# The attention blocks of a hybrid encoder layer: from eight written-out blocks to a loop, with another split of VectorE's work

## The chip, the cores and the metric

The kernel runs on one core of a Trainium2 chip. The metric is device time in microseconds (us) of one execution. A core has TensorE (PE in the profile; PEld are its weight loads), VectorE (DVE), ScalarE (ACT), GpSimd (POOL) and SyncE (SP). All of them run their own instruction streams and meet only at semaphores; SP and POOL here mostly issue DMA transfers.

## What is computed

One encoder layer for 1024 tokens of width 2048: a combined input projection, three groups of heads (A: gated DeltaNet; B: windowed attention; C: attention into 256 memory tokens), and an output projection. The change touches the stage of groups B and C alone. Cut to that:

```
def windowed_gqa_with_sink(q, k, v, sink):        # group B: 8 query heads of 64, 2 key heads
    kw, vw = band(k), band(v)                     # block n sees key blocks n-1, n, n+1 (384 keys)
    s = einsum('bnqhgd,bnkhd->bnhgqk', qb, kw) * (d ** -0.5)
    s = where(mask, s, -inf)                      # |i - j| <= 128
    m = maximum(max(s, axis=-1), sink_l)
    p = exp(s - m)
    p = p / (sum(p, axis=-1) + exp(sink_l - m))
    o = einsum('bnhgqk,bnkhd->bnqhgd', p, vw)
def memory_cross_attention(q, k, v):              # group C: 4 heads of 128, 256 keys
    p = softmax(einsum('bshd,bmhd->bhsm', q, k) * (d ** -0.5))
    return einsum('bhsm,bmhd->bshd', p, v)
# both outputs are multiplied by silu(z), their gate from the projection
```

## The kernel before

The program runs five stages, one after another, with all engines meeting between them: projection (names pr_), gates (gt_), DeltaNet (dl_), attention (at_), output projection (ou_). The attention stage first prepares keys, values and norms, and then works through eight blocks of 128 queries (`BLK`, `h`). A block has five units `u`: units 0 to 3 hold two heads of group B each, one per key head, with 384 keys; unit 4 (`LAST`) holds the four heads of group C with 256 keys each.

Each engine has its instructions in an order written out by hand:

- PE: `scores` (L1561 for B, L1566 for C) two units ahead, then `transposes` of the normalised probabilities (L1580, L1585), `rotate` for the next block's rotary queries (L1546), and `values`, the product with the value rows (L1594 for B, L1601 for C).
- DVE: `maxima` one unit ahead: one fused operation per head (L1438) scales the scores in PSUM, adds the window mask, writes them to `sm` and gives the row maximum; then two small ones (L1443, L1446). `probabilities` adds the sink term, takes the reciprocal and scales the two rows of probabilities (L1460 to L1466; for unit 4 L1469 and L1473). `queries` (L1422 to L1429) makes the next block's queries. `results` (L1482) multiplies the output by its gate, once for B and once for C.
- ACT: `exps` (L1350, L1357), one unit ahead, and `take_t`, the copies of the transposed probabilities out of PSUM (L1370, L1373).
- SP: loads of `q_in` (L1285, L1286) and `z_in` (L1289, L1290) for the coming blocks, and stores of both results (L1295, L1298), all in one queue.
- POOL: three memsets at the stage's start, and nothing in the blocks.

The values and results of block `h - 1` stand in unit 0 of block `h`; only those of the last block stand behind its slot. `rotate` and `queries` for block `h + 1` stand in unit 1 of block `h`. There is one pair of result buffers and one PSUM bank (`po`) for both products, so the second product of `values` waits for the first result. All eight blocks are written out: `blocks` is a loop of the program that writes the kernel and leaves no loop on the chip. The DeltaNet stage has the other form: `heads` writes out heads 0 and 1, puts heads 2 to 5 into a loop on the chip of two passes with two heads each, and writes out heads 6 and 7. In such a loop, semaphore values and addresses that depend on the block are made by register instructions.

The scores use keys and queries of 64 features. Key head 0 and its query head lie in partitions 0 to 63, key head 1 and its query head in 64 to 127, so L1561 issues two matmuls of 64 rows each, into two PSUM banks.

## Time and profile before

| what | us |
|---|---|
| median of 3 runs (lowest, highest) | 2458.05 (2452.92, 2459.77) |
| the profiled execution, its own time | 2452.92 |
| its span in the trace | 2451.3 |
| PE busy | 2186.9 (89% of the span) |
| DVE busy | 1117.8 (46%) |
| ACT busy | 658.4 (27%) |
| POOL busy | 379.4 (15%) |

The attention stage lies between 1840 and 2079 us of the span; its blocks begin at 1900 us. Busy shares over the whole span mix five stages with different limits, so the stage has to be read by itself. A row of the timeline gives start, length, engine, line and operation, and in brackets how long the engine had been idle and for what. A row of the groups gives line, operation, count, busy time in us and mean in ns, and behind the second bar the idle time just before. A matmul on 32-bit data shows as two records.

### The profile page before, as it was taken

To read this page: it belongs to the slowest core of one execution; us is meant where nothing else is said; L and a number is where in the kernel's file an instruction comes from. 1 tells how busy PE (TensorE), PEld (TensorE's weight loads), DVE (VectorE), ACT (ScalarE), POOL (GpSimd) and SP (SyncE) were. 2 spreads that over 40 slices of the span, in tenths; PEclk is the share of its full clock that TensorE was granted. 3 is DMA by queue.
4 is the path that set the end of the run, shared out by engine and by line. 5 is a ranking of instruction groups with operands and counts; after the bars stand their busy time and mean duration, and the time that the engine had idled before them with its cause. 6 is when DMAs were issued, how large, how long until landed. Compare 5 with 4: busy or idle time off the path is not lost. (4 is left out here: it accounts for less than half of the span.)

```text
span 2451.3 us, 29437 instructions
## 1 busy us (share of the span) xinstructions
PE 2186.9 (89%) x11392; PEld 1818.5 (74%) x11392; DVE 1117.8 (46%) x1874; ACT 658.4 (27%) x1000; POOL 379.4 (15%) x227
## 2 busy tenths in 40 slices
PE   6999999999999999999537999899985776899998
PEld 6788888888888888888426887788874443688887
DVE  7754335434344111221146777566652775522222
ACT  5511111111111011110034544444322554411111
POOL 4300000000000000000046565465500000000000
PEclk9999999999999999999768999999995999899999
DMA  6421222112122221221121222122005221743432
GB/s 225 163 104 52 77 77 77 65 63 82 72 77 77 77 69 59 77 77 52 38 82 59 78 78 78 62 78 78 18 13 172 61 78 53 273 155 137 155 137 86
DMA packets 81227, 219.94 MB, mean 90 GB/s; under 512 B 7489, under 2 KB 33217, under 8 KB 76913
## 3 DMA queue, kind: packets, MB, share of 16 engines
q1 hardware_dynamic: 71584, 183.55, 22.1%
q0 software_dynamic: 9552, 35.19, 3.7%
q8 instruction: 57, 0.93, 0.2%
q14 instruction: 34, 0.27, 0.0%
HBM read 174.02 MB, written 44.70 MB: 89 GB/s over the span
## 5 line engine op out<-in xcount | busy, mean ns | idle before, releaser
L73 PE MATMUL pr_acc<-x_hi,pr_w_lo 128*128 128x512 f32 (+1 forms) x1760 | 675.8, 384 | 26.1 <-DVE pr_w_lo L386 23.5
L74 PE MATMUL pr_acc<-x_lo,pr_w_hi 128*128 128x512 f32 (+1 forms) x1760 | 674.3, 383 | 0.0
L75 PE MATMUL pr_acc<-x_hi,pr_w_hi 128*128 128x512 f32 (+1 forms) x1760 | 674.2, 383 | 0.0
L73 PEld LDWEIGHTS pr_acc<-x_hi,pr_w_lo 128*128 128x128 f32 x1760 | 334.2, 190 | 91.4 <-issue 18.3
L74 PEld LDWEIGHTS pr_acc<-x_lo,pr_w_hi 128*128 128x128 f32 x1760 | 334.4, 190 | 63.6 <-issue 0.2
L75 PEld LDWEIGHTS pr_acc<-x_hi,pr_w_hi 128*128 128x128 f32 x1760 | 334.3, 190 | 63.7
L314 ACT ACTIVATE pr_w_hi<-pr_w_raw 128x1024 fp32r<-128x1024 f32 x118 | 124.8, 1059 | 758.0 <-PE pr_acc L75 739.3
L464 DVE TENSOR_TENSOR pr_padded<-pr_acc,pr_rstd 128x512 f32<-128x512 f32 x80 | 55.2, 692 | 501.5 <-PE pr_acc L75 501.4
L73 PE MATMUL ou_acc<-ou_w_hi,ou_m_lo 128*128 128x512 f32 x512 | 200.2, 391 | 18.0 <-DVE ou_w_lo L1721 18.0
L75 PE MATMUL ou_acc<-ou_w_hi,ou_m_hi 128*128 128x512 f32 x512 | 199.9, 390 | 0.0
L74 PE MATMUL ou_acc<-ou_w_lo,ou_m_hi 128*128 128x512 f32 x512 | 199.9, 390 | 0.0
L233 POOL DMA_DIRECT2D proj_scratch<-pr_res x51 | 27.2, 534 | 1076.6 <-DVE pr_res L485 850.3
L1721 DVE TENSOR_TENSOR ou_w_lo<-ou_w_raw,ou_w_hi 128x2048 fp32r<-128x2048 f32 x32 | 73.3, 2292 | 199.3 <-ACT ou_w_hi L1688 199.3
L386 DVE TENSOR_TENSOR pr_w_lo<-pr_w_raw,pr_w_hi 128x1024 fp32r<-128x1024 f32 x118 | 147.8, 1288 | 0.3
L1688 ACT ACTIVATE ou_w_hi<-ou_w_raw 128x2048 fp32r<-128x2048 f32 x32 | 61.3, 1916 | 260.8 <-PE ou_acc L75 255.4
L1097 PE MATMUL dl_ring<-dl_wt,dl_mt 128*128 128x128 f32 x768 | 106.8, 289 | 24.7 <-POOL dl_mt L869 15.7
L73 PEld LDWEIGHTS ou_acc<-ou_w_hi,ou_m_lo 128*128 128x128 f32 x512 | 96.7, 189 | 38.2 <-ACT ou_m_hi L1693 18.2
L476 DVE SCALAR_TENSOR_TENSOR pr_conv<-pr_padded,pr_head_taps,pr_conv 128x1024 f32<-128x1024 f32 x96 | 123.3, 1285 | 3.4
L1097 PEld LDWEIGHTS dl_ring<-dl_wt,dl_mt 128*128 128x128 f32 x768 | 96.1, 198 | 36.6 <-DVE dl_wt L937 24.5
L1103 PE MATMUL dl_ring<-dl_dt,dl_wt 128*128 128x128 f32 x768 | 100.5, 286 | 17.5 <-DVE dl_wt L929 17.5
L1103 PEld LDWEIGHTS dl_ring<-dl_dt,dl_wt 128*128 128x128 f32 x768 | 96.6, 200 | 26.1 <-DVE dl_wt L929 18.8
L74 PEld LDWEIGHTS ou_acc<-ou_w_lo,ou_m_hi 128*128 128x128 f32 x512 | 96.7, 189 | 20.2
(217 smaller groups left out, 2640.6 us busy)
## 6 DMA issues: line engine op xcount, KB each, us to landing
pr_w_raw<-in_w_in SPq DMA_DIRECT2D x118, 512.0 KB, 4.6
ou_w_raw<-in_w_out SPq DMA_DIRECT2D x32, 1024.0 KB, 4.8
proj_scratch<-pr_res POOLq DMA_DIRECT2D x51, 512.0 KB, 4.3
dl_qk<-proj_scratch SPq DMA_DIRECT2D x8, 1024.0 KB, 5.0
dl_grow<-gate_rows SPq DMA_DIRECT2D x8, 1024.0 KB, 7.1
dl_brow<-gate_rows SPq DMA_DIRECT2D x8, 1024.0 KB, 9.9
ou_x_in<-in_x SPq DMA_DIRECT2D x8, 1024.0 KB, 7.2
out<-ou_res POOLq DMA_DIRECT2D x8, 1024.0 KB, 4.7
```

Of the source, the lines that this page charges most:

```text
L73: pe.matmul(out, w_lo, x_hi, start=first, stop=False)
L74: pe.matmul(out, w_hi, x_lo, start=False, stop=False)
L75: return pe.matmul(out, w_hi, x_hi, start=False, stop=last)
L233: pool.dma_start(proj[bass.ds(first + j, 1)].rearrange("a p n -> p (a n)"), res[:, j % 2]).then_inc(s_st, 16)
L314: return act.activation(w_hi[:, b], w_raw[:, b], ACT.Copy).then_inc(s_hi, 1)
L386: dve.tensor_tensor(w_lo[:, b], w_raw[:, b], w_hi[:, b].bitcast(F32), ALU.subtract).then_inc(s_lo, 1)
L464: dve.tensor_tensor(body[:, bass.ts(h, HALF)], acc[:, bank + h], rstd[:, bass.ts(h, HALF)], ALU.mult).then_inc(s_taken, 1)
L476: dve.scalar_tensor_tensor(conv[:], src, w, conv[:], ALU.mult, ALU.add).then_inc(s_tap, 1)
L1097: last = pe.matmul(ring[:, b, bass.ts(i, P)], mt[:, 2 * b + i], d[:, 2 * b + i], start=True, stop=True)
L1103: last = pe.matmul(as_blocks(ring[:, b, bass.ts(i, P)], LEVELS[level]), zz[:, 2 * b + i], left_d(parity, 2 * b + i, 1, level), start=True, ...
L1688: act.activation(w_hi[:, q % 2], w_raw[:, q % 2], ACT.Copy).then_inc(w_h, 1)
L1721: dve.tensor_tensor(w_lo[:, q % 2], w_raw[:, q % 2], w_hi[:, q % 2].bitcast(F32), ALU.subtract).then_inc(w_l, 1)
```

## The change

Seven things change, all in the attention stage.

1. The blocks get the form of `heads`: blocks 0 and 1 written out, blocks 2 to 5 in a loop on the chip with two passes of two blocks, blocks 6 and 7 written out, on all five engines.
2. The fused operation becomes three: one scale-and-mask per head (L1443 of the new kernel) and one reduction for both heads (L1446), which the next small operation waits for.
3. `values` and `results` of block `h` stand at the end of block `h`, not in unit 0 of the next.
4. `rotate` and `queries` for block `h + 1` stand in unit 0, not in unit 1.
5. `k_pad` has two copies, each with the other key head's partitions zero, and the scores are two matmuls of 128 rows, one after the other on the same rows of the array.
6. GpSimd copies each block's window of value rows into `v_win`, which the product with the values reads, since a loop needs it at an address of its own; and GpSimd issues the stores of the results.
7. SP's loads of `q_in` now also wait for the results of two blocks before.

```diff
-        k_pad = n.sb("k_pad", [P, SEQ + 2 * P])
+        k_pad = n.sb("k_pad", [P, 2, SEQ + 2 * P])
         v_rows = n.sb("v_rows", [P, BLK + 2, P])
+        v_win = n.sb("v_win", [P, 2, 3, P])
...
-        LOWEST = -3e38
-
-        def blocks(slot):
-
-            for h in range(BLK):
-                slot(h, h % 2, h < BLK - 1, 0 if h == 0 else 2 if h == BLK - 1 else 1)
+
+        def blocks(eng, slot):
+
+            slot(0, 0, True, 0)
+            slot(1, 1, True, 1)
+            with eng.Fori(1, BLK // 2 - 1) as i:
+                slot(i * 2, 0, True, 1)
+                slot(i * 2 + 1, 1, True, 1)
+            slot(BLK - 2, 0, True, 1)
+            slot(BLK - 1, 1, False, 2)
 
         def after(h, k):
 
-            return h >= k
+            return not isinstance(h, int) or h >= k
 
...
                     sp.wait_ge(b_mem, h - 1)
+                    sp.wait_ge(b_res, h * 2 - 2)
                 sp.dma_start(q_in[:, parity, 0:4], proj_block(T_BQ, h)).then_inc(l_q, 16)
                 sp.dma_start(q_in[:, parity, 4:8], proj_block(T_CQ, h)).then_inc(l_q, 16)
-                if after(h, 2):
-                    sp.wait_ge(b_res, h * 2 - 2)
                 sp.dma_start(z_in[:, parity, 0:4], proj_block(T_BZ, h)).then_inc(l_z, 16)
                 sp.dma_start(z_in[:, parity, 4:8], proj_block(T_CZ, h)).then_inc(l_z, 16)
 
             load(0, 0)
-            def store(h):
-                sp.wait_ge(b_res, h * 2 + 1)
-                sp.dma_start(mixed[A_HEADS:A_HEADS + 4, :, bass.ds(h * P, P)].rearrange("a p n -> p a n"),
-                             out_b[:]).then_inc(st_b, 16)
-                sp.wait_ge(b_res, h * 2 + 2)
-                sp.dma_start(mixed[A_HEADS + 4:A_HEADS + 8, :, bass.ds(h * P, P)].rearrange("a p n -> p a n"),
-                             out_c[:]).then_inc(st_c, 16)
-
-            def slot(h, parity, more, w):
-                if more:
-                    load(h + 1, 1 - parity)
-                if h > 0:
-                    store(h - 1)
-
-            blocks(slot)
-            store(BLK - 1)
-            sp.wait_ge(st_b, 16 * BLK)
-            sp.wait_ge(st_c, 16 * BLK)
+            blocks(sp, lambda h, parity, more, w: load(h + 1, 1 - parity) if more else None)
...
+            pool.wait_ge(k_vd, 2)
+            pool.wait_ge(p_zero, 3)
+
+            def slot(h, parity, more, w):
+
+                if after(h, 2):
+                    pool.wait_ge(b_o, h * 2 - 2)
+                pool.tensor_copy(v_win[:, parity], v_rows[:, bass.ds(h, 3)]).then_inc(b_win, 1)
+                pool.wait_ge(b_res, h * 2 + 1)
+                pool.dma_start(mixed[A_HEADS:A_HEADS + 4, :, bass.ds(h * P, P)].rearrange("a p n -> p a n"),
+                               out_b[:]).then_inc(st_b, 16)
+                pool.wait_ge(b_res, h * 2 + 2)
+                pool.dma_start(mixed[A_HEADS + 4:A_HEADS + 8, :, bass.ds(h * P, P)].rearrange("a p n -> p a n"),
+                               out_c[:]).then_inc(st_c, 16)
+
+            blocks(pool, slot)
+            pool.wait_ge(st_b, 16 * BLK)
+            pool.wait_ge(st_c, 16 * BLK)
...
-                        dve.tensor_tensor_reduce(sm[:, odd, i], ps[:, odd, i, 0:W], window[:, which],
-                                                 rq[:, h, 2 * u + i:2 * u + i + 1], LOWEST, ALU.add, ALU.max,
-                                                 mx[:, odd, i:i + 1]).then_inc(b_a, 1)
+                        dve.scalar_tensor_tensor(sm[:, odd, i], ps[:, odd, i, 0:W], rq[:, bass.ds(h, 1), 2 * u + i],
+                                                 window[:, which], ALU.mult, ALU.add).then_inc(b_a, 1)
                     dve.wait_ge(b_a, h * 8 + (2 * u + 2))
+                    dve.tensor_reduce(mx[:, odd, 0:2], sm[:, odd], AX_X, ALU.max).then_inc(b_m, 1)
+                    dve.wait_ge(b_m, h * 6 + (u + 1))
...
                     probabilities(h, u, (parity + u) % 2)
-                    if h > 0 and u == 0:
-                        results(h - 1, 1 - parity, 0)
-                        results(h - 1, 1 - parity, 1)
-                    if more and u == 1:
+                    if more and u == 0:
                         queries(h + 1, 1 - parity)
+                results(h, parity, 0)
+                results(h, parity, 1)
 
             def NEXT_WINDOW(h):
-                return 2 if h == BLK - 2 else 1
+                return 2 if isinstance(h, int) and h == BLK - 2 else 1
 
             queries(0, 0)
             maxima(0, 0, 0, 0)
-            blocks(slot)
-            results(BLK - 1, 1, 0)
-            results(BLK - 1, 1, 1)
+            blocks(dve, slot)
...
                     for g in range(2):
-                        rows = slice(64 * g, 64 * g + 64)
-                        last = pe.matmul(ps[:, odd, g, 0:W], q_rope[rows, parity, u], k_pad[rows, bass.ds(h * P, W)],
+                        last = pe.matmul(ps[:, odd, g, 0:W], q_rope[:, parity, u], k_pad[:, g, bass.ds(h * P, W)],
...
             def values(h, parity):
                 pe.wait_ge(b_td, h * 10 + 8)
+                pe.wait_ge(b_win, h + 1)
...
-                        last = pe.matmul(po[64 * g:64 * g + 64, :], v_rows[:, h + kc, 64 * g:64 * g + 64],
+                        last = pe.matmul(po[64 * g:64 * g + 64, :], v_win[:, parity, kc, 64 * g:64 * g + 64],
...
-                    if h > 0 and u == 0:
-                        values(h - 1, 1 - parity)
                     transposes(h, u, (parity + u) % 2)
-                    if more and u == 1:
+                    if more and u == 0:
                         rotate(h + 1, 1 - parity)
+                values(h, parity)
...
-            values(BLK - 1, 1)
+            blocks(pe, slot)
```

In the two listings that follow, a row is a line, an operation, its output and inputs by the program's names, and a size; "x2" counts equal rows in a row. First VectorE, from the end of a block's unit 4 into the next block's queries. Before (`at_sm,at_mx` is the fused operation, the row with `at_mx` alone the read of its maximum; `at_out_b` and `at_out_c` are the results of the block before):

```order
L1473 TENSOR_SCALAR at_prob<-at_prob,at_rsum 128x256 x4
L1438 ISA at_sm,at_mx<-at_ps,at_window,at_rq 128x384
L1438 ISA at_mx 128x1
L1438 ISA at_sm,at_mx<-at_ps,at_window,at_rq 128x384
L1438 ISA at_mx 128x1
L1443 SCALAR_TENSOR_TENSOR at_negm<-at_mx,at_nsink 128x2
L1446 TENSOR_TENSOR at_diff<-at_negm,at_nsink 128x2
L1460 TENSOR_TENSOR at_rsum<-at_rsum,at_sinks 128x2
L1462 RECIPROCAL at_rsum<-at_rsum 128x2
L1466 TENSOR_SCALAR at_prob<-at_prob,at_rsum 128x384 x2
L1482 SCALAR_TENSOR_TENSOR at_out_b<-at_po,at_z_in 128x512
L1482 SCALAR_TENSOR_TENSOR at_out_c<-at_po,at_z_in 128x512
```

Now, from the end of block 1 into the loop:

```order
L1479 TENSOR_SCALAR at_prob<-at_prob,at_rsum 128x256 x4
L1488 SCALAR_TENSOR_TENSOR at_out_b<-at_po,at_z_in 128x512
L1488 SCALAR_TENSOR_TENSOR at_out_c<-at_po,at_z_in 128x512
L1255 UNCONDITIONAL_BRANCH
L1255 ISA
L1439 REGISTER_ALU
L1440 REGISTER_ALU
L1443 ISA
L1443 SCALAR_TENSOR_TENSOR at_sm<-at_ps,at_rq,at_window 128x384
L1443 ISA
L1443 SCALAR_TENSOR_TENSOR at_sm<-at_ps,at_rq,at_window 128x384
L1445 ISA
```

The two results stand right behind the four scalings of unit 4, with no unit's work between them; a branch into the loop and register instructions have come in, and the reduction follows behind the two scale-and-mask operations.

On TensorE, around the end of the second block, before:

```order
L1561 MATMUL at_ps<-at_k_pad,at_q_rope 128x384 x2
L1585 MATMUL at_tp<-c_ident,at_prob 128x128 x8
L1561 MATMUL at_ps<-at_k_pad,at_q_rope 128x384 x2
L1594 MATMUL at_po<-at_pt_b,at_v_rows 64x512 x6
L1601 MATMUL at_po<-at_pt_c,at_mem_v 128x128 x8
L1580 MATMUL at_tp<-c_ident,at_prob 128x128 x6
```

and now:

```order
L1562 MATMUL at_ps<-at_k_pad,at_q_rope 128x384 x2
L1586 MATMUL at_tp<-c_ident,at_prob 128x128 x8
L1596 MATMUL at_po<-at_pt_b,at_v_win 64x512 x6
L1603 MATMUL at_po<-at_pt_c,at_mem_v 128x128 x8
L1255 UNCONDITIONAL_BRANCH
```

The product with the values has moved ahead of the scores of the next block's unit 2, directly behind the transposes of unit 4.

## Rows read from the trace of the kernel before

**Rows 1.** Windows: start:end, length, busy by engine, clock, DMA share, GB/s.
```profile
1960.00:1980.00 20.00, 14.90 (x80) 8.54 (x80) 14.39 (x49) 10.33 (x34) 0.00 (x0) 0.96 0.27 79
```

**Rows 2.** Groups of instructions, 1860 to 2100 us.
```profile
L1438 DVE CUSTOM_DVE_ANT_0 at_sm<-at_ps,at_window,at_rq 128x384 f32<-128x384 f32 x64 | 36.8, 612 | 1.8 <-PE at_ps L1561 1.8
L1561 PE MATMUL at_ps<-at_k_pad,at_q_rope 64*128 64x384 f32 x128 | 33.2, 604 | 4.6 <-ACT at_prob L1357 2.9 <-DVE at_q_rope L1429 1.5
```

**Rows 3.** Timeline: start, length, engine, line; one block of attention.
```profile
1960.46 1.14 DVE L1473 TENSOR_SCALAR at_prob<-at_prob,at_rsum 128x256 f32<-128x256 f32 x4
...
1961.52 0.61 DVE L1438 CUSTOM_DVE_ANT_0 at_sm<-at_ps,at_window,at_rq 128x384 f32<-128x384 f32 x1
...
1961.66 1.09 PE L1585 MATMUL at_tp<-c_ident,at_prob 128*128 128x128 f32 x8 [0.55 <-DVE at_prob L1473]
...
1963.38 0.75 DVE L1466 TENSOR_SCALAR at_prob<-at_prob,at_rsum 128x384 f32<-128x384 f32 x2
...
1963.53 2.79 PE L1594 MATMUL at_po<-at_pt_b,at_v_rows 128*64 128x512 f32 x12
...
1966.37 0.69 DVE L1482 SCALAR_TENSOR_TENSOR at_out_b<-at_po,at_z_in 128x512 f32<-128x512 f32 x1 [2.24 <-PE at_po L1594]
...
1969.27 0.69 DVE L1482 SCALAR_TENSOR_TENSOR at_out_c<-at_po,at_z_in 128x512 f32<-128x512 f32 x1 [2.21 <-PE at_po L1601]
...
1969.88 0.61 DVE L1438 CUSTOM_DVE_ANT_0 at_sm<-at_ps,at_window,at_rq 128x384 f32<-128x384 f32 x1
...
1972.40 0.69 DVE L1422 TENSOR_TENSOR at_q_rope<-at_q_in,at_qcos 128x512 f32<-128x512 f32 x1
...
1982.12 1.15 DVE L1473 TENSOR_SCALAR at_prob<-at_prob,at_rsum 128x256 f32<-128x256 f32 x4
```

**Rows 4.** Groups of VectorE by form, whole span.
```profile
L952 DVE SCALAR_TENSOR_TENSOR dl_fin<-dl_po,dl_onorm,dl_osq 128x512 f32<-128x512 f32 x16 | 11.0, 726 | 7.0 <-ACT dl_osq L767 7.0
...
L1448 DVE TENSOR_REDUCE at_mx<-at_ps 128x4 f32<-128x1024 f32 x8 | 9.8, 1220 | 0.0
...
L450 DVE COPY pr_head_taps<-pr_taps 128x15 f32 x8 | 1.3, 168 | 0.3 <-DVE pr_rstd L442 0.3
```

**Rows 5.** The small operation behind the fused one, 1860 to 2100 us.
```profile
L1443 DVE SCALAR_TENSOR_TENSOR at_negm<-at_mx,at_nsink 128x2 f32<-128x2 f32 x32 | 5.2, 161 | 1.1
```

**Rows 6.** Timeline: the end of the last block.
```profile
2066.27 1.14 DVE L1473 TENSOR_SCALAR at_prob<-at_prob,at_rsum 128x256 f32<-128x256 f32 x4
...
2067.47 1.97 PE L1585 MATMUL at_tp<-c_ident,at_prob 128*128 128x128 f32 x8 [2.11 <-DVE at_prob L1473]
...
2075.71 0.69 DVE L1482 SCALAR_TENSOR_TENSOR at_out_c<-at_po,at_z_in 128x512 f32<-128x512 f32 x1 [2.21 <-PE at_po L1601]
2076.43 0.37 SPq L1298 DMA_DIRECT2D mixed_scratch<-at_out_c  x1
```

**Rows 7.** Timeline of VectorE where the DeltaNet loop jumps back.
```profile
1563.05 0.42 DVE L961 COPY dl_vnew<-dl_ring 128x256 f32<-128x256 f32 x1 [0.81 <-PE dl_ring L1134]
1567.24 0.77 DVE L937 STREAM_TRANSPOSE dl_wt<-dl_dt 128x256 f32<-128x256 f32 x2 [3.76 <-issue]
```

**Rows 8.** Timeline of SyncE's queue: stores of successive DeltaNet heads.
```profile
1455.79 0.37 SPq L700 DMA_DIRECT2D mixed_scratch<-dl_fin  x1
...
1522.70 0.36 SPq L700 DMA_DIRECT2D mixed_scratch<-dl_fin  x1
...
1597.05 0.35 SPq L700 DMA_DIRECT2D mixed_scratch<-dl_fin  x1
```

**Rows 9.** Timeline: the first fused operation of the stage.
```profile
1900.73 0.62 DVE L1438 CUSTOM_DVE_ANT_0 at_sm<-at_ps,at_window,at_rq 128x384 f32<-128x384 f32 x1 [1.76 <-PE at_ps L1561]
```

**Rows 10.** DMA issues: transfer, queue, count, size, microseconds to landing.
```profile
at_q_in<-proj_scratch SPq DMA_DIRECT2D x16, 256.0 KB, 3.3
```

**Rows 11.** Timeline: last store of the kernel, from GpSimd's queue.
```profile
2444.14 0.69 DVE L1731 TENSOR_TENSOR ou_res<-ou_acc,ou_x_in 128x512 f32<-128x512 f32 x1 [2.03 <-PE ou_acc L75]
2445.48 0.75 POOL L1707 DMA_DIRECT2D out<-ou_res  x1 [42.75 <-DVE ou_res L1731]
```

More of the change, by code:

```diff
@@ L1239, in attention_stage @@
             n.sem(x) for x in ("k_sq", "k_sum", "k_root", "k_rc", "k_n", "k_rot", "k_out", "k_v", "k_vd", "k_mt", "k_mk"))
-        b_rot, b_q, b_mem = (n.sem(x) for x in ("b_rot", "b_q", "b_mem"))
+        b_win, b_rot, b_q, b_mem = (n.sem(x) for x in ("b_win", "b_rot", "b_q", "b_mem"))
         b_s, b_a, b_m, b_n, b_e, b_es, b_d, b_p = (
@@ L1346, in exps @@
                     act.wait_ge(b_n, h * 9 + (2 * u + 2))
-                    if not (h == 0 and u < 2):
+                    if not (isinstance(h, int) and h == 0 and u < 2):
                         act.wait_ge(b_t, h * 10 + (2 * u - 2))
@@ L1384, in _ @@
             exps(0, 0, 0, 0)
-            blocks(slot)
+            blocks(act, slot)
         @block.vector
@@ L1407, in _ @@
                 rows = slice(64 * g, 64 * g + 64)
-                dve.tensor_tensor(k_pad[rows, P:P + SEQ], k_in[rows, :], k_tmp[rows, :], ALU.add).then_inc(k_out, 1)
+                dve.tensor_tensor(k_pad[rows, g, P:P + SEQ], k_in[rows, :], k_tmp[rows, :], ALU.add).then_inc(k_out, 1)
             dve.wait_ge(p_root, 2)
@@ L1432, in maxima @@
                 dve.wait_ge(b_s, h * U + (u + 1))
-                if not (h == 0 and u < 2):
+                if not (isinstance(h, int) and h == 0 and u < 2):
                     dve.wait_ge(b_e, h * 12 + (-4, 0, 2, 4, 6)[u])
@@ L1537, in _ @@
             pe.wait_ge(k_vd, 2)
-            pe.wait_ge(p_zero, 3)
             pe.wait_ge(p_w, 3)
@@ L1549, in scores @@
             def scores(h, u, odd, parity):
-                if not (h == 0 and u < 2):
+                if not (isinstance(h, int) and h == 0 and u < 2):
                     if u in (1,):
@@ L1575, in transposes @@
                         pe.wait_ge(b_p, h * 12 + 12)
-                    if not (h == 0 and u == 0):
+                    if not (isinstance(h, int) and h == 0 and u == 0):
                         pe.wait_ge(b_td, h * 10 + (2 * u + i - 1))
@@ L1619, in _ @@
             scores(0, 1, 1, 0)
-            blocks(slot)
-            values(BLK - 1, 1)
+            blocks(pe, slot)
 def output_stage(nc, c, mixed, w_out, x, out):
```

5 lines of the change are left out of this document (2 added, 3 removed).

## The prediction

> **What bounds the kernel now.** I read the windows first, then the groups of instructions of the attention stage, then its timeline block by block. The change is confined to that stage, so the limits of the others don't matter. In 20 us in the middle of the blocks VectorE is busy for 14.39 us, TensorE for 14.90 and ScalarE for 10.33, at a mean granted clock of 0.96 [rows 1]: nobody is full, so the order decides. The timeline shows whose order. VectorE's four scalings of unit 4 start at 1960.46 and, a block later, at 1982.12 [rows 3]: a block takes 21.66 us. Within it VectorE stands still for long only ahead of its two results: 2.24 us for the product with the values of group B, 2.21 us for that of group C [rows 3]. Ahead of the fused operations it waited 1.8 us in the whole stage, in one place [rows 2, 9]. A unit (fused operations, small ones, normalisation) runs from 1969.88 to 1972.40, that is 2.52 us [rows 3], and ScalarE's exponentials and TensorE's scores fit beside it. So the stage is one chain: VectorE's work plus two waits for the values, eight times. What is added to VectorE, or to the path through the values, is added to the time; what is added to another engine is not until it overtakes this chain.
>
> **The sum, part by part.** It starts from the profiled execution's own 2452.92 us (span 2451.3 and 1.6 around it), the lowest of the three runs; the median, 2458.05, is 5.1 us above it.
>
> *The split of the fused operation.* The fused form takes 0.61 us for 384 columns [rows 2]. Its replacement reads PSUM, a scalar and an SBUF tile. A like operation took 726 ns for 512 columns [rows 4]. For the slope I take 2 and 1024 columns at 161 and 1220 ns, 1.04 ns a column [rows 4, 5]; so 384 columns cost 0.726 - 128 x 0.00104 = 0.59 us, 0.02 less than the fused one. What is new is the reduction over both heads, 768 columns: 1.220 - 256 x 0.00104 = 0.95 us. It stands between two operations that wait for it, which adds a hand-over of 0.03 us (2076.40 to 2076.43 [rows 6]). Net 0.96 us per unit; 4 units in 8 blocks are 32, so 30.7 us. All of it lies on the chain. Bounds: 0.75 us a unit (24 us) if the columns stream faster from SBUF, and the full 1220 ns row (39 us). I keep 30.7.
>
> *Values and results at the block's end.* Now a block's four scalings start at 1960.46 and the next unit at 1961.52, 1.06 us; that unit would end 2.52 us later, at 1964.04, and the next begins at 1969.88 because the results lie between, 5.84 us [rows 3]. Together 6.90. After the change TensorE can start the transposes of unit 4 1.20 us after the scalings begin (2066.27 to 2067.47 in the last block, which already has the new order [rows 6]), they take 1.09 us, from the start of the product to the first result it is 2.84 us (1963.53 to 1966.37), to the second 2.90 and from there to the next unit 0.61 [rows 3]: 8.64 us. The difference is 1.74 us; what is late next is the transposes of unit 4, which used to run beside the next unit. Block 7 has this order already, so 7 x 1.74 = 12.2 us. Bounds: 1.09 us less a block, if the product could be set up beside the transposes (4.6 us); and the last block as it was, 2066.27 to 2075.71 and 0.61 more, 10.05 us, with transposes that took 1.97 instead of 1.09 [rows 6]: 3.15 a block, 22 us.
>
> *The jump back of the loop.* The stage before has the same shape of loop with one jump back. There VectorE stood still for 3.76 us for nothing but issue [rows 7], and the distance of two stores, 66.9 us for one pass's heads, was 74.4 across the jump [rows 8]. In the attention loop the jump of VectorE comes at the point where everybody waits for VectorE. I take 4 us once, between 0 and 7.4. Register instructions fall under running operations: the heads written out and those in the loop have the same 66.9. I add 0.5, up to 6.
> By the Trainium skill, "Runtime: NRT & Kernel Launch", section "Instruction fetch mechanics", a taken branch stalls only when its target is outside the two pages of 256 instructions that are held. The loop body of VectorE has 216 instructions, the DeltaNet one 355, which also fits into two pages and yet stalled. Taken at its word the rule gives 0 here and a sum 4 us lower; this trace is on the side of a stall.
>
> *Loads of `q_in`.* They now start when the results of the block before are done, and the queries stand one unit earlier. SyncE's second issue is about 0.4 us behind the first and the landing takes 3.3 us [rows 10], so 3.7 to 3.8 us after the block's start. VectorE comes there after one unit, 2.52 + 0.96 = 3.5 us. The rotation on TensorE stands behind transposes that end some 0.5 us later still, so most of the 0.3 is hidden. Six loads have the new wait: 2 us in all, between 0 and 8. Behind the waiting instruction stand only `z_in` loads, which are wanted 20 us later.
>
> *Scores with 128 rows.* Four records of 604 ns fit into 33.2 / 32 = 1.04 us a unit, since the two halves overlap [rows 2]. One after the other they cost at most twice that: 1.04 us more a unit for TensorE. A block of TensorE has 14.90 / 20 x 21.66 = 16.1 us now, and 20.3 then, in a block of some 28. VectorE's longer unit covers it; without this cover it would be 33 us. Only the very first scores are bare: VectorE waited 1.76 us for them [rows 9]; I add 1.3, at most 1.76.
>
> *Work on GpSimd.* The copy into `v_win`, the larger memset and the block stores are hidden: GpSimd does nothing else, and the copy for a block has a whole block's time. Only the last store is bare. SyncE issued it 0.03 us after the result [rows 6]; GpSimd's last store started at 2445.48, 0.65 after a result that ended at 2444.83, and its issue took 0.75 instead of 0.37 [rows 11]. 1.0 us, up to 2.5.
>
> The sum: 30.7 + 12.2 + 4 + 0.5 + 2 + 1.3 + 1.0 = 51.7 us, and 2452.9 + 51.7 = 2504.6. A block away from the jump should take 21.66 + 4 x 0.96 + 1.74 + 0.3 = 27.5 us.
>
> **Rivals.**
>
> *The clock at the end of every block.* TensorE gets longer pauses. In the last block it had been idle for 2.11 us when its transposes ran at 1.97 us instead of 1.09 [rows 3, 6]. If that happens in each block it costs 3.15 - 1.74 = 1.4 us more in seven, 10 us: 2514.5. Against it: more matmul time in each block, 128 rows one after the other; the middle of the stage stood at 0.96 [rows 1].
>
> *The loads come late.* With two loads of `q_in`, two of `z_in` and two stores all released by the same pair of results, the landing could take twice its 3.3 us; 3.3 us in six blocks are 20, less the 2 that are counted: 2523. Against it: `q_in` is issued first, and 3.3 us is the median of loads that already met stores.
>
> *No stall at the jump.* The DeltaNet jump may be dear because its body is long. The projection's loop on VectorE, eight passes and short, starts with L450, which shows 0.3 us of idle time in all [rows 4]. With 216 instructions the attention loop could be like that: 2500.6.
>
> *No change, because the waits absorb the work.* VectorE's waits ahead of the results are 4.45 us a block, 35.6 in eight. If TensorE had the products ready when VectorE arrives, they would go, and so would the 12.2 us of the second part: 51.7 - 35.6 - 12.2 = 3.9, that is 2456.8, not slower by what can be told. It decides from the point where the products no longer depend on VectorE's last operation. Against it: the new order puts them directly behind the transposes of unit 4, which need just that operation. I see almost nothing for it.
>
> **How the numbers follow.** The forecast's own case 0.70, the clock 0.12, late loads 0.08, no stall 0.06, no change 0.02; 0.02 is left for what I don't see, half of it faster. The predicted time is that of the first case, 2504.6. Low end: reduction at 0.75 us (-7), no stall (-4), block ends cheaper by 1 us (-7): 2487. High end: the clock (+10), the reduction at its full row (+8), the stall at 7.4 (+3), with one or two of the small terms: 2528, which holds the late loads too. 0.3% (7.4 us) is about what a measurement of this kernel can tell from no change. All cases but two lie far above that: slower 0.97, same 0.02, faster 0.01.
>
> **What would show it.** In the changed profile the reduction L1446 should stand 32 times at 0.95 us, L1443 64 times at 0.59, and the starts of L1479 some 27.5 us apart. VectorE's idle time ahead of the first result of a block should be about 4.0 us (8.64 less 0.61, 2.90 and the 1.14 of the scalings), ahead of the second 2.2 as now. Between blocks 3 and 4 an idle time of some 4 us for issue should stand on VectorE, and nowhere else. The idle time ahead of L1427 should be under 0.5 us; above 2 the loads were late. Transposes at 1.97 us in the blocks would show the clock. The prediction is wrong if the reduction runs much faster than its PSUM relative, or if a block's length differs from 27.5 by over 1.5 us.

## The result and the profile after the change

The changed kernel takes 2513.16 us (median, 2510.6 to 2515.64) against 2457.74 us (2452.92 to 2459.77) on the same chip: a ratio of 1.0228 with a 95% interval of 1.021 to 1.0247, or 55.4 us more. The forecast was 2504.6 us, 8.6 us under the median: its sum of 51.7 us is 3.7 us short of 55.4, and it starts from the lowest time of the kernel before, 4.8 us under that kernel's median. The profiled execution of the changed kernel, 2516.64 us, is the slowest of its five, and that of the kernel before, 2452.92 us, the fastest of its four, so the two traces differ by 63.7 us; the terms below are compared in the traces, the totals in the medians.

First the groups of VectorE in the attention stage (1895 to 2150 us) of the changed kernel: line, engine, operation, tiles, shapes and count, then busy time and mean ns of one, then the idle time ahead of them and what ended it.

```profile
L1443 DVE SCALAR_TENSOR_TENSOR at_sm<-at_ps,at_rq,at_window 128x384 f32<-128x384 f32 x64 | 36.4, 610 | 3.3 <-PE at_ps L1562 3.0 <-issue 0.2
L1446 DVE TENSOR_REDUCE at_mx<-at_sm 128x2 f32<-128x768 f32 x32 | 30.5, 953 | 1.1
L1454 DVE TENSOR_REDUCE at_mx<-at_ps 128x4 f32<-128x1024 f32 x8 | 9.8, 1223 | 4.6 <-PE at_ps L1567 4.6
L1431 DVE TENSOR_TENSOR at_q_tmp<-at_px,at_sin 128x512 f32<-128x512 f32 x8 | 5.5, 692 | 6.2 <-PE at_px L1548 6.2
L1488 DVE SCALAR_TENSOR_TENSOR at_out_c<-at_po,at_z_in 128x512 f32<-128x512 f32 x8 | 5.5, 692 | 17.4 <-PE at_po L1603 17.4
L1427 DVE TENSOR_TENSOR at_q_rope<-at_q_in,at_qcos 128x512 f32<-128x512 f32 x8 | 5.5, 691 | 7.8 <-DMA at_q_in<-proj_scratch 7.7
L1488 DVE SCALAR_TENSOR_TENSOR at_out_b<-at_po,at_z_in 128x512 f32<-128x512 f32 x8 | 5.5, 691 | 34.8 <-PE at_po L1596 34.8
```

The reduction stands there 32 times at 953 ns. The same groups of the kernel before, in the same stretch, are these; its L1448 had no idle time at all [rows 4].

```profile
L1438 DVE CUSTOM_DVE_ANT_0 at_sm<-at_ps,at_window,at_rq 128x384 f32<-128x384 f32 x64 | 36.8, 612 | 1.8 <-PE at_ps L1561 1.8
L1482 DVE SCALAR_TENSOR_TENSOR at_out_c<-at_po,at_z_in 128x512 f32<-128x512 f32 x8 | 5.5, 692 | 17.7 <-PE at_po L1601 17.7
L1426 DVE TENSOR_TENSOR at_q_tmp<-at_px,at_sin 128x512 f32<-128x512 f32 x8 | 5.5, 691 | 4.7 <-PE at_px L1546 4.7
L1482 DVE SCALAR_TENSOR_TENSOR at_out_b<-at_po,at_z_in 128x512 f32<-128x512 f32 x8 | 5.5, 691 | 21.1 <-PE at_po L1594 21.1
```

Taken together: VectorE is busy for 31.9 us more over the whole span (1149.7 against 1117.8), its wait ahead of the first result grew by 13.7 us, and four waits grew that were small or absent: for `q_in` by 7.8, for group C's scores by 4.6, for the rotation by 1.5 and for the scores by 1.5. The wait for the second result fell by 0.3. That is 60.7 of the 63.7 us. Of the 13.7 us, 1.05 belong to the last block, whose order did not change (6.45 us ahead of its first result against 5.40); the seven others waited 4.05 us on average against 2.24. Another 2.0 us lie at the stage's end, which makes 62.7: they stand ahead of VectorE's first operation in the output stage, which cannot start before the last store has landed. Before, then after:

```profile
2083.99 2.52 DVE L1717 TENSOR_TENSOR ou_m_lo<-ou_res,ou_m_hi 128x1024 fp32r<-128x1024 f32 x2 [7.59 <-ACT ou_m_hi L1693]
```
```profile
2148.16 2.51 DVE L1717 TENSOR_TENSOR ou_m_lo<-ou_res,ou_m_hi 128x1024 fp32r<-128x1024 f32 x2 [9.55 <-ACT ou_m_hi L1693]
```

The last result ended at 2076.40 and at 2138.62; its store was issued 0.03 us later by SyncE and 0.29 us later by GpSimd, and the issue took 0.37 and 0.75 us.

The next view is the start of block 2 on TensorE, then what VectorE waits for there.

```profile
1961.21 1.46 PE L1562 MATMUL at_ps<-at_k_pad,at_q_rope 128*128 x4
1965.43 0.87 PE L1581 MATMUL at_tp<-c_ident,at_prob 128*128 128x128 f32 x6 [2.76 <-DVE at_prob L1472]
1967.16 2.07 PE L1548 MATMUL at_px<-at_q_in,at_rot_q 128*128 128x512 f32 x2 [0.87 <-DMA at_q_in<-proj_scratch]
1969.03 1.97 PE L1562 MATMUL at_ps<-at_k_pad,at_q_rope 128*128 x4
1974.09 1.54 PE L1581 MATMUL at_tp<-c_ident,at_prob 128*128 128x128 f32 x6 [3.10 <-DVE at_prob L1472]
1975.43 2.61 PE L1567 MATMUL at_ps<-at_kvt,at_q_mem 128*128 128x256 f32 x8
```
```profile
1967.37 0.69 DVE L1427 TENSOR_TENSOR at_q_rope<-at_q_in,at_qcos 128x512 f32<-128x512 f32 x1 [1.75 <-DMA at_q_in<-proj_scratch]
...
1969.36 0.69 DVE L1431 TENSOR_TENSOR at_q_tmp<-at_px,at_sin 128x512 f32<-128x512 f32 x1 [0.90 <-PE at_px L1548]
...
1978.08 1.22 DVE L1454 TENSOR_REDUCE at_mx<-at_ps 128x4 f32<-128x1024 f32 x1 [0.27 <-PE at_ps L1567]
```

The first scores take 1.46 us. After a pause of 2.76 us for probabilities, 0.87 us of transposes and another 0.87 us without work the rotation starts at 1967.16, and the same scores then take 1.97 us; after a pause of 3.10 us the scores of group C take 2.61. In both places the mean granted clock is near half of the full one (0.58 and 0.64 in the windows below), so for most of these stretches it stood at the lower of its two levels, 1.2 GHz of 2.4. These are the windows, first one of the stage in the kernel before, then three of this block and one of the stage in the changed kernel: stretch, us, busy PE, PEld, DVE, ACT, POOL, PEclk, DMA share, GB/s.

```profile
1900.00:2076.00 176.00, 127.30 (x686) 74.64 (x682) 125.78 (x428) 96.51 (x304) 0.00 (x0) 0.95 0.20 59
```
```profile
1966.00:1970.00 4.00, 3.13 (x7) 1.56 (x6) 1.73 (x3) 0.88 (x3) 0.00 (x0) 0.58 0.58 160
1970.00:1974.00 4.00, 0.99 (x3) 0.20 (x2) 3.79 (x11) 0.75 (x3) 0.00 (x0) 0.93 0.01 2
1974.00:1978.00 4.00, 3.91 (x16) 3.46 (x17) 3.64 (x10) 2.87 (x10) 0.00 (x0) 0.64 0.00 0
1900.00:2138.00 238.00, 166.97 (x686) 100.81 (x686) 157.03 (x396) 99.83 (x304) 14.92 (x22) 0.86 0.14 43
```

TensorE is busy for 72% of the stage before and for 70% after, but its mean clock fell from 0.95 to 0.86.

Last the jump of the loop, on VectorE between blocks 3 and 4.

```profile
2017.33 0.69 DVE L1488 SCALAR_TENSOR_TENSOR at_out_b<-at_po,at_z_in 128x512 f32<-128x512 f32 x1 [4.09 <-PE at_po L1596]
2020.16 0.69 DVE L1488 SCALAR_TENSOR_TENSOR at_out_c<-at_po,at_z_in 128x512 f32<-128x512 f32 x1 [2.14 <-PE at_po L1603]
2021.00 1.14 DVE L1443 SCALAR_TENSOR_TENSOR at_sm<-at_ps,at_rq,at_window 128x384 f32<-128x384 f32 x2 [0.15 <-issue]
```

It costs 0.15 us, where the DeltaNet loop's cost 3.76 [rows 7]. The unit-4 scalings (L1479) start at 1983.50, 2012.10, 2043.08, 2074.07 and 2104.20: blocks of 28.6, 31.0, 31.0 and 30.1 us, where 27.5 was forecast. The first two intervals of the stage are 28.7 and 30.1 us.

### The profile page after: what moved, and what is told of

Read it like the earlier page. It is cut to its first block and busy times, and to the rows that moved or that the text cites. A ratio compares the mean times of both kernels' runs of the same rounds, so it can differ in the third digit from the quotient of the medians.

```text
span 2515.0 us, 29848 instructions
## 1 busy us (share of the span) xinstructions
PE 2230.5 (89%) x11392; PEld 1849.5 (74%) x11392; DVE 1149.7 (46%) x1842; ACT 661.9 (26%) x1000; POOL 397.0 (16%) x251
## 5 line engine op out<-in xcount | busy, mean ns | idle before, releaser
L73 PEld LDWEIGHTS pr_acc<-x_hi,pr_w_lo 128*128 128x128 f32 x1760 | 334.4, 190 | 91.6 <-issue 21.4
L74 PEld LDWEIGHTS pr_acc<-x_lo,pr_w_hi 128*128 128x128 f32 x1760 | 334.6, 190 | 63.7 <-issue 0.2
```

The costliest lines, as they stand in the source:

```text
L73: pe.matmul(out, w_lo, x_hi, start=first, stop=False)
L74: pe.matmul(out, w_hi, x_lo, start=False, stop=False)
```

## The experiments

Eight kernels start from the changed one and four from the kernel before. Medians of different batches are compared directly, since the kernel before stood between 2456.9 and 2458.3 us beside all of them.

**The split alone.** Is the added work all that the split costs? In the kernel before only the fused operation is replaced:

```diff
-    dve.tensor_tensor_reduce(sm, ps, window, rq, LOWEST, ALU.add, ALU.max, mx)
+    dve.scalar_tensor_tensor(sm, ps, rq, window, ALU.mult, ALU.add)
...
+    dve.tensor_reduce(mx[:, odd, 0:2], sm[:, odd], AX_X, ALU.max)
```

> The kernel before, with the split alone: two scale-and-mask operations and one reduction in place of the two fused ones. Nothing else of the change. Theory (VectorE's work is the chain, and TensorE at 64 rows has more pauses in longer units): 30.7 us for the work and 3 to 10 us for a lower clock, 2492 to 2499 us. Rival (no cost beyond the work): 2489 us. Rival (the added work partly fills the waits for the values): 2480 us or less.

Measured: 2487.86 us, ratio 1.0122 (1.0105 to 1.0139), 30.2 us more than the kernel before in its batch. The first term of the sum, 30.7, is shown for the order of before: order, loop and loads are unchanged here. The rival, no cost beyond the work, was right on the time. The theory had the lower clock right but not its price: the stage's mean clock fell from 0.95 to 0.87, and the idle times shifted (rotation 4.7 to 10.8 us, first result 21.1 to 16.8), with little left over (2.4 us over all waits for TensorE).

**Values and results back in the next block.** Loads released early as in the next experiment; values and results of block `h - 1` stand in unit 0 of block `h` again. The loop, the 128-row scores, GpSimd's stores and the early queries stay.

```diff
+    if after(h, 1) and u == 0: results(h - 1, 1 - parity, 0); results(h - 1, 1 - parity, 1)
     if more and u == 0: queries(h + 1, 1 - parity)
-    results(h, parity, 0); results(h, parity, 1)
```

> The changed kernel with the loads of q_in as in e_load and with values and results back in unit 0 of the next block, in the loop; split, 128-row scores, loop and stores as in the change. Against e_load (2512): theory (transposes of unit 4 run beside the next unit again) 12 us less, and more if TensorE's pause at a block's start closes and its clock holds: 2495 to 2500 us. Rival (at the slower clock the deferred products wait as long): 2508 us or more.

Measured: 2487.89 us, ratio 1.0126 (1.0109 to 1.0143): 24.4 us less than its neighbour with early loads (2512.28), twice the 12.2 of the sum, and the same time as the split alone. So what the change does besides the split, the late loads and the place of values and results comes to nothing that can be told apart from zero, taken together: the loop, the 128 rows, the early queries and GpSimd's copies and stores are all in this kernel. That is a balance and not a zero for each of them. The late last store is in this kernel too, and 128 rows alone are a gain further below; the early queries and the copies into `v_win` were not tried by themselves. Where the 24.4 us lay is told by three groups of VectorE in the deferred form:

```profile
L1455 DVE TENSOR_REDUCE at_mx<-at_ps 128x4 f32<-128x1024 f32 x8 | 9.8, 1222 | 4.2 <-PE at_ps L1571 4.2
L1489 DVE SCALAR_TENSOR_TENSOR at_out_b<-at_po,at_z_in 128x512 f32<-128x512 f32 x8 | 5.5, 692 | 18.9 <-PE at_po L1600 18.9
L1432 DVE TENSOR_TENSOR at_q_tmp<-at_px,at_sin 128x512 f32<-128x512 f32 x8 | 5.5, 685 | 1.9 <-PE at_px L1552 1.9
```

With the results at the block's end the same three idle times are 6.1, 34.7 and 8.7 us. The first result accounts for 15.8 us, the rotation for 6.8, group C's scores for 1.9: 24.5 together. Our reading: with the results ahead of the queries VectorE has something to do while TensorE transposes and rotates; without them it arrives early at both.

**Loads that don't wait for the results.** The two loads of `q_in` are issued ahead of the wait for the results.

```diff
-    sp.wait_ge(b_res, h * 2 - 2)
     sp.dma_start(q_in[:, parity, 0:4], proj_block(T_BQ, h)).then_inc(l_q, 16)
     sp.dma_start(q_in[:, parity, 4:8], proj_block(T_CQ, h)).then_inc(l_q, 16)
+    if after(h, 2): sp.wait_ge(b_res, h * 2 - 2)
```

> The changed kernel, with SyncE's loads of q_in no longer waiting for the results of two blocks before (only the loads of z_in do), as it was before the change. Theory (late loads pause TensorE, and the pause lowers its clock): VectorE's idle time ahead of L1427, 7.8 us in the changed kernel, falls under 1 us, and the waits at a half clock in the middle of the blocks (4.6 us ahead of the reduction of unit 4, 1.5 us more ahead of L1431) go with it: 2513.2 - 14 = 2499 us. Rival (the clock falls for VectorE's longer units alone): only the 7.8 us go, 2505 us, and the 4.6 us stay. Rival (loads are hidden anyway by the rotation): 2511 to 2513 us.

Measured: 2512.28 us (2510.62 to 2513.64), ratio 1.0218 (1.0201 to 1.0235): no gain that can be told, where the theory had 14 us and the second rival, loads hidden by the rotation, 0 to 2. The 7.8 us for `q_in` are gone from its trace, and these two groups took over (6.2 and 4.6 us of idle time in the changed kernel):

```profile
L1432 DVE TENSOR_TENSOR at_q_tmp<-at_px,at_sin 128x512 f32<-128x512 f32 x8 | 5.5, 692 | 8.7 <-PE at_px L1549 8.7
L1455 DVE TENSOR_REDUCE at_mx<-at_ps 128x4 f32<-128x1024 f32 x8 | 9.8, 1224 | 6.1 <-PE at_ps L1568 6.1
```

4 of the 7.8 us came back there. Between the two profiled executions 3.7 us are left, between the medians 0.9. A wait named in a group is not a price: behind the load stood the rotation, which starts after the transposes in any case.

**The blocks written out.**

```diff
-    with eng.Fori(1, BLK // 2 - 1) as i:
-        slot(i * 2, 0, True, 1); slot(i * 2 + 1, 1, True, 1)
+    for h in range(BLK):
+        slot(h, h % 2, h < BLK - 1, 0 if h == 0 else 2 if h == BLK - 1 else 1)
```

> The changed kernel with all eight blocks written out instead of the loop; everything else of the change stays. Theory (the jump cost 0.15 us and register instructions some 0.5 us a block): blocks in the loop get shorter by 0.5 to 1 us each, 2510 to 2511 us. Rival (register instructions delay the waits and the loads' issue more, since the loop's blocks took 30.2 us against 28.7 us for a block written out): 1.5 us in each of four blocks, 2507 us or less. Rival (the loop was cheap and fetching more code costs as much): 2513 us.

Measured: 2516.08 us (2512.39 to 2519.11), ratio 1.0239 (1.0222 to 1.0256), which is no less than with the loop. The jump and the register instructions together cost nothing that can be measured with four executions that spread over 6.7 us; the sum had 4.5 us for them.

**The fused operation back, blocks written out.** The fused operation in the new order, so the split's price there:

> As e_unroll, with the fused scale, mask and maximum back in place of the two scale-and-mask operations and the reduction. Against e_unroll: theory (VectorE's own work is the chain) 32 x 0.96 = 30.7 us less. Because units get shorter, the loads are later against them: up to 6 us come back, so 25 to 31 us less, about 2483 us. Rival (TensorE with 128-row scores and a lower clock takes over as the bound): 15 us less or fewer, about 2496 us.

Measured: 2493.42 us, ratio 1.014 (1.0123 to 1.0157): 22.7 us less than the kernel with written-out blocks, where the work removed is 31.9. A part came back as waits: for `q_in` 7.6 to 11.9 us, for the rotation 5.3 to 8.0, for group C's scores 1.8 to 6.0, at a stage clock of 0.85 instead of 0.93. So the terms do not add, and the split's price depends on the order it stands in: 30.2 us in the old one, 22.7 in the new. Likewise all of the rest, late loads, 128 rows and stores included, costs 36 us with the fused operation (2493.42 against 2457.7), and 28 us, 58 less 30.2, once the split is in.

**Half the rows for the scores, blocks written out.** Each of the two matmuls of a unit contracts its own 64 rows again, as before the change.

```diff
-    last = pe.matmul(ps[:, odd, g, 0:W], q_rope[:, parity, u], k_pad[:, g, bass.ds(h * P, W)],
+    rows = slice(64 * g, 64 * g + 64)
+    last = pe.matmul(ps[:, odd, g, 0:W], q_rope[rows, parity, u], k_pad[rows, g, bass.ds(h * P, W)],
```

> As e_unroll, with the scores as two matmuls of 64 rows that overlap on the array, as before the change (key head 1 read from the copy that holds it in partitions 64 to 127). Against e_unroll: theory (TensorE's scores are covered but for the first ones and for the scores of unit 4 at a half clock) 1.3 us less at the start and up to 4.6 us less ahead of unit 4's reduction: 2 to 6 us less. Rival (less matmul time makes TensorE's pauses longer and its clock lower): 0, or up to 3 us more. Rival (the scores are on the chain everywhere): 20 us less or more.

Measured: 2523.61 us (2520.04 to 2526.02), ratio 1.0265 (1.0248 to 1.0282), 7.5 us more than with 128 rows, although TensorE is relieved, and the two sets of executions do not overlap. The theory had 2 to 6 us less; the rival of a lower clock had the direction, with at most 3 us. Groups of TensorE, 128 rows first:

```profile
L1557 PE MATMUL at_ps<-at_k_pad,at_q_rope 128*128 128x384 f32 x128 | 52.7, 542 | 6.5 <-ACT at_prob L1357 5.0 <-DVE at_q_rope L1429 1.5
L1591 PE MATMUL at_po<-at_pt_b,at_v_win 128*64 128x512 f32 x96 | 23.2, 619 | 0.0
```
```profile
L1558 PE MATMUL at_ps<-at_k_pad,at_q_rope 64*128 64x384 f32 x128 | 35.5, 642 | 6.5 <-ACT at_prob L1357 5.0 <-DVE at_q_rope L1429 1.5
L1592 PE MATMUL at_po<-at_pt_b,at_v_win 128*64 128x512 f32 x96 | 27.1, 706 | 0.0
```

17.2 us of scores went; the values got 14% slower at a stage clock of 0.79 instead of 0.93, VectorE's wait for the first result rose from 33.1 to 39.5 us, and its waits for the rotation and for group C's scores by 4.2 us each. That work sits on the path, the scores did not. The trace overstates the step of the clock, since the profiled execution with 128 rows is the fastest of its four: over the whole span it has 0.951, the other three 0.942 to 0.947, and the four with 64 rows 0.940 to 0.941.

**Scores issued twice.** The reverse: in units 2 and 3 both matmuls are issued a second time into the same bank, overwriting it with the same values.

```diff
-    for g in range(2):
+    for g in (0, 1, 0, 1) if u in (2, 3) else (0, 1):
```

> The changed kernel, with the two score matmuls of units 2 and 3 issued twice over (the second pair writes the same values over the first), so TensorE does 1.4 us more work twice a block, in the two pauses of 2.8 and 3.1 us ahead of the transposes of units 0 and 1. No result changes. Theory (TensorE's pauses drop its clock to 1.2 GHz for 84 of the stage's us, and the slow stretches make VectorE wait): the granted clock of 1900 to 2120 us rises from 0.86 to above 0.95, the waits ahead of unit 4's reduction (4.6 us) and half of the rotation's go, 4 to 8 us less than the changed kernel, about 2507 us, although TensorE has 22 us more to do. Rival (more work is more time): the doubled scores delay the transposes, 2515 us or more. Rival (the clock doesn't matter off the chain): 2513 us with a clock of 0.95.

Measured: 2508.81 us (2506.72 to 2509.11), ratio 1.0204 (1.0187 to 1.0221): 4.3 us less than the changed kernel with the scores of 16 units done twice. The two intervals overlap a little, so the gain alone is weak evidence; but the slowest of the four executions, 2509.11, is under the fastest of the changed kernel, 2510.6, the clock over the whole span is 0.955 to 0.956 in all four against 0.946 to 0.950, and the trace moved as it should. The window of 1900 to 2120 us and the group that had waited 6.2 us:

```profile
1900.00:2120.00 220.00, 162.10 (x714) 96.10 (x714) 156.34 (x396) 97.25 (x302) 14.17 (x21) 0.96 0.15 46
```
```profile
L1431 DVE TENSOR_TENSOR at_q_tmp<-at_px,at_sin 128x512 f32<-128x512 f32 x8 | 5.5, 692 | 2.7 <-PE at_px L1548 2.6
```

The clock is 0.96, where the changed kernel has 0.86 in the same 220 us. The wait for the rotation fell from 6.2 to 2.7 us, that for `q_in` from 7.8 to 6.5, that for group C's scores from 4.6 to 0.6. The waits for the rotation and for group C's scores together fell from 10.8 to 3.3 us. All that was added are matmuls whose results nobody waits for, and what changed with them is the clock, so the lower clock causes most of these waits.

**A longer loop body.** 80 one-column memsets at the start of each block of the loop: the body on VectorE has 376 instructions in place of 216 (the DeltaNet one has 355).

```diff
+    if not isinstance(h, int):
+        for i in range(80):
+            dve.memset(spare[:, i:i + 1], 0.0)
```

> The changed kernel with 80 tiny memsets of a spare column at the start of each loop block on VectorE, so that the loop body of VectorE has 376 instructions instead of 216 (DeltaNet's has 355, and stood 3.76 us at its jump; the attention loop stood 0.15 us). Only the idle time for issue at the jump between blocks 3 and 4 is read; the memsets themselves add some 5 us a block. Theory (the length of the body decides whether the jump's target is still held): 3 to 5 us of idle time for issue at the jump. Rival (something else in DeltaNet's jump): under 0.5 us.

Measured, in a single run: 2528.51 us. Timeline of VectorE at the memsets, block 2 (first pass) and block 4 (behind the jump):

```profile
1961.08 0.59 DVE L1495 MEMSET at_spare<- 128x1 f32 x35
1962.01 1.30 DVE L1495 MEMSET at_spare<- 128x1 f32 x45 [0.33 <-issue]
...
2028.62 1.02 DVE L1495 MEMSET at_spare<- 128x1 f32 x35 [2.38 <-issue]
2032.85 1.30 DVE L1495 MEMSET at_spare<- 128x1 f32 x45 [3.21 <-issue]
```

The jump now costs 5.6 us in two pieces. So the stall comes with the longer body, as the rival in the prediction had it, not with jumps as such.

**The same body 80 instructions later.** 80 more memsets ahead of block 1.

> The padded loop once more (80 one-column memsets in each block of the loop), with 80 more memsets ahead of block 1, so that the loop's body stands 80 instructions later in VectorE's program. In the padded kernel VectorE stood 2.38 us at its jump and 3.21 us again after 35 memsets of the second pass; in the first pass there was a short pause (0.33 us) at that same 36th memset. Theory: instructions are fetched in blocks with fixed borders, one border lies at that memset, the body of 376 then touches three blocks, and the jump goes to a block no longer held. Moved by 80 it touches two, so both stalls go and the time is about 5.6 us less and 1.9 us more for the memsets, some 2525 us. Rival: any body of over 256 instructions stalls, wherever it lies: the two stalls stand, at the start of the body and somewhere in it, and the time is about 2530 us.

Measured: 2530.23 us (2528.89 to 2531.57), ratio 1.0296 (1.0266 to 1.0326). Block 4, behind the jump:

```profile
2029.99 2.29 DVE L1495 MEMSET at_spare<- 128x1 f32 x80 [2.53 <-issue]
2034.16 1.14 DVE L1444 SCALAR_TENSOR_TENSOR at_sm<-at_ps,at_rq,at_window 128x384 f32<-128x384 f32 x2 [1.89 <-issue]
```

Both pieces stand (2.53 and 1.89 us), the second one 45 memsets further into the body. The theory fell: the body stalls at either place. How long a body may be (something between 216 and 355 instructions) is left open, and so is what sets the two pieces.

**The kernel before with DeltaNet heads written out.** Does such a stall lie on the path?

```diff
-    with eng.Fori(1, A_HEADS // 2 - 1) as i:
-        slot(i * 2, 0, True, True); slot(i * 2 + 1, 1, True, True)
+    for h in range(A_HEADS): slot(h, h % 2, h < A_HEADS - 1, h > 0)
```

> The kernel before with its eight DeltaNet heads written out, no loop. Its DeltaNet loop shows DVE standing 3.76 us and then 1.44 us with nothing to wait for at its one turn. Theory: that stall lies on the path, and about 5 to 7 us go, to 2451 us. Rival: DVE has slack in that stage (PE is busy 428 of 500 us), so nothing moves, 2457 us.

Measured: 2450.68 us (2443.58 to 2451.43), ratio 0.997 (0.9959 to 0.998). 6.2 us went. In the kernel before VectorE stood 3.76 us at the jump [rows 7], and a second time 2.2 us later:

```profile
1569.44 0.77 DVE L937 STREAM_TRANSPOSE dl_wt<-dl_dt 128x256 f32<-128x256 f32 x2 [1.44 <-issue]
```

With the heads written out neither stands in the trace, and the attention stage starts at 1833.07 instead of 1840.20. The gain (4.9 to 10 us by the interval) has room for the whole 5.2 us, so the stall was on the path as far as this run can tell; the edit also takes out the loop's register instructions, which were not tried apart. The two profiled spans differ by 1.6 us only (2449.7 against 2451.3), but they are of the slowest execution with heads written out and of the fastest of the kernel before.

**The kernel before with its waits filled.** `results` for B in unit 1 and for C in unit 2 of the next block; the first product of values in unit 0, the second behind unit 1.

```diff
-    if h > 0 and u == 0: results(h - 1, 1 - parity, 0); results(h - 1, 1 - parity, 1)
+    if h > 0 and u in (1, 2): results(h - 1, 1 - parity, u - 1)
```

> The kernel before with its two results spread over two units: B's result (h - 1) in DVE's unit 1 and C's in unit 2, PE's first product of values in unit 0 and the second behind unit 1. The kernel before lets DVE wait 21.1 us for the first products and 17.7 us for the second. Theory: these waits are only an order in which DVE asks too early; with a unit's work between, 7 blocks save about 4.4 us each, 31 us, to about 2427 us. Rival one: the products now stand ahead of scores in PE's queue while DVE has nothing stored up, so half comes back as waits for scores, about 2442 us. Rival two: DVE is not what sets the pace once it waits less (PE at its lower clock does), 2455 us or more.

Measured: 2433.47 us (2432.1 to 2435.14), ratio 0.9906 (0.989 to 0.9923), 23.4 us less than before. Groups of VectorE:

```profile
L1426 DVE TENSOR_TENSOR at_q_tmp<-at_px,at_sin 128x512 f32<-128x512 f32 x8 | 5.5, 692 | 10.5 <-PE at_px L1545 10.5
L1482 DVE SCALAR_TENSOR_TENSOR at_out_b<-at_po,at_z_in 128x512 f32<-128x512 f32 x8 | 5.5, 687 | 6.7 <-PE at_po L1593 6.5
L1482 DVE SCALAR_TENSOR_TENSOR at_out_c<-at_po,at_z_in 128x512 f32<-128x512 f32 x8 | 5.5, 686 | 2.2 <-PE at_po L1602 2.2
```

The two waits fell from 38.8 to 8.9 us, 29.9 less, where the theory had 31, but the time fell by less. 5.8 came back ahead of the rotation, 1.7 ahead of the scores and 1.0 ahead of group C's reduction; 21.4 are left, and the profiled spans differ by 20.9 (2451.3 to 2430.4). So something does come back, as the first rival said, but a quarter of the gain and not half, and most of it as a wait for the rotation.

**Both edits together.**

> Both edits of the other two kernels of this batch. Theory: the two stages lie behind each other, so the gains add, about 2420 us. Rival: one of the two gives nothing, 2427 to 2451 us.

Measured: 2427.62 us (2423.63 to 2428.94), ratio 0.9878 (0.9861 to 0.9894). 29.2 us less than before, and 23.4 + 6.2 = 29.6: they add, although the sum falls short of the 2420 us expected. This is the fastest of all, 85.5 us under the changed kernel.

## Why the prediction was right and where it failed

The direction, the time within the range, and the size of the two largest direct effects were right. Several steps were not. That the sum came as near as 3.7 us is luck in part. The term for values and results was too low by 12 us, that for the jump and its register instructions too high by 4.5. And with the measured prices of the table (30.2, 24.4, 0, 0.9, 1.3 and 2.0) the sum would be 58.8 us, above the 55.4: the 128 rows, worth 7.5 us in the written-out form, stood in it only as a cost.

| term of the sum | forecast, us | what the runs show, us |
|---|---|---|
| the split | 30.7 | 31.9 busy time; 30.2 by itself in the kernel before, 22.7 in the new order |
| values and results at the block's end | 12.2 | 12.7 ahead of the first result in seven blocks; 24.4 with all that follows from it |
| jump and register instructions | 4.5 | 0.15 at the jump; nothing by written-out blocks |
| loads of `q_in` | 2 | 7.8 idle; 0.9 when removed |
| first scores with 128 rows | 1.3 | 1.3 (3.02 us of wait against 1.76) |
| last store | 1.0 | 2.0 |
| sum | 51.7 | 55.4 in medians |

*The split*: right on the work, by two steps that are both read off. The estimate of 0.95 us by the slope is the 953 ns of the group, the 0.59 us of the other half was 0.61. Taking the PSUM row as a guide for a reduction from SBUF was safe here. "All of it lies on the chain" held in the old order; in the new one a part of it fills waits for TensorE and the loads.

*Values and results at the block's end*: the step was mis-sized by half. Its direct part held: a wait of 4.0 us for the first result was forecast, and 4.09 stands at 2017.33. What the step left out is what the results had covered. In unit 0 of the kernel before they kept VectorE busy or waiting while TensorE went on; once gone from there, VectorE reaches the queries and group C's reduction before TensorE is ready: 8.7 and 6.1 us with early loads, 1.9 and 4.2 when the results are put back. The prediction named the transposes of unit 4 as what is late next, and asked it of no other place.

*The clock*: the prediction put the rival at the block's end, 10 us, chance 0.12. There it did not come: the wait for the first result was as forecast, and the transposes of unit 4 took 1.97 us in the last block alone, as before. It came in the middle of the blocks, after pauses of 2.76 and 3.10 us on TensorE. Longer units on VectorE are one cause (with the split alone in the kernel before the mean of a rotation matmul rose from 660 to 949 ns), the new order is another (with the fused operation in it, 1071 ns). The argument against it ("more matmul time in each block") pointed the right way, as 64 rows and doubled scores show, but the middle of the stage before, at 0.96 [rows 1], was no measure for units that are over a third longer (2.52 to 3.48 us by its own figures).

*The jump*: wrong. The prediction carried over 3.76 us from a loop of 355 instructions to one of 216; its own rival, chance 0.06, was right about this term. By the Trainium skill, "Runtime: NRT & Kernel Launch", section "Instruction fetch mechanics", a jump stalls if its target is outside the window of two pages of 256 instructions. For 216 instructions the trace agrees (0.15 us). A body of 376, which is below 512, stalled at both places in the program where it was put, for 5.6 and for 4.4 us, as did the DeltaNet one of 355 for 5.2. Read as "a body shorter than two pages is safe", which is how the prediction read it, the rule is not what the runs show, and the measurement decides; where the page borders lie no run here shows.

*The loads*: mis-sized as an idle time, 7.8 us where 2 were forecast (the bound was 8), since the second load of block 2's pair is issued at 1962.86, 0.8 us behind the block's start where 0.4 was counted, and the rotation that waits for it starts 4.30 us later, at 1967.16, where 3.3 was counted [rows 10]. In the kernel with written-out blocks that load is issued after 0.5 us, so the loop makes 0.3 us of it; there the rotation starts 4.40 us behind the issue, and the waits are 7.6 us all the same. The median landing over the whole kernel is still 3.3 us. As a price it was 0.9 us, because the rotation is late as well. The argument that "most of the 0.3 is hidden" was the right one, made about the wrong amount.

*The last store*: the term was too small by half. GpSimd issues it 0.26 us later than SyncE did, where 0.62 was counted, and takes 0.38 us longer over it, as counted; but the wait behind it is 2.0 us longer (7.59 to 9.55), inside the bound of 2.5. What makes up the rest is open.

*The blocks*: 27.5 us were forecast; three of four intervals between 28.6 and 31.0 us lie beyond the prediction's own bound of 1.5 us. So this step failed, and it is the clearest sign in the trace that a term was missing, though the total is inside the range.

## What to carry to other kernels

Before an operation is moved away from a place, list what it covered there, and compare with the arrival time of whatever the next instructions wait for; the new wait at its new place was only half of the price here. A price found in one order need not hold in another: the split cost 30 us in the old order and 23 in the new. When a wait shows in a group, take the cause away before calling it a cost: of 7.8 us for a load 0.9 were to be had. And a wait of an in-order engine for a product that it asks for too early can be filled by shifting the request by one unit, which gave 23 us without touching any operation.

## What the runs showed of the hardware

Less matmul work made the kernel slower and repeated matmul work made it faster: with 17.2 us fewer of scores the stage's mean granted clock fell from 0.93 to 0.79 and the time rose by 7.5 us; with the scores of 16 units repeated the clock rose from 0.86 to 0.96 and the time fell by 4.3. In this stage, where TensorE pauses for some 3 us between short bursts and VectorE waits for each burst, matmuls off the path bought speed on it.

A loop's jump cost VectorE 0.15 us with a body of 216 instructions, and 5.2, 5.6 and 4.4 us, in two pieces each, with bodies of 355, 376 and 376. A one-column memset takes 59 ns, but a row of 35 took 0.59 or 1.02 us and one of 45 took 1.30, so they start every 16 to 28 ns, and 80 in a row took 1.65 to 2.29 us.
